# Loads of the first samples' cache pages issued one stage earlier, with ScalarE's exponential placed behind the copies and the bias strips issued first

## What was changed

- In the prompt's sparse layer the strips of group 0 are issued at the block's start, before the late weight loads, instead of after the early loads of group 1.
- The selection pages of sample 0 are loaded during the last group, into a room of the arena that lies over buffers of that stage (`pages_s[0]` at `base_nsa`), guarded by waits on their last readers. Before, they were loaded at the head of the sample part: five by SyncE, three by GpSimd.
- The compression pages of sample 1 are loaded in the last group too, into `pages_c[0]`, once sample 0's are in order. The two rooms of compression pages thereby swap their parity, and sample 1's pages are put in order before the first turn instead of in the middle of it.
- In ScalarE's turn the exponential of the compression branch comes behind all copies of transposed pairs, instead of between the second and the third pair of copies. TensorE's first half of the compression waits for seven (then eight) of the copies instead of eight.

```diff
-            dve.wait_ge(ld_cmp[j], (b - j) * 64 + 128)
+            dve.wait_ge(ld_cmp[j], landed)
...
+    pages_s = [arena.block[:, base_nsa:base_nsa + 4096].rearrange("p (t a c) -> p t a c", t=4, a=2)]
...
                 if not first:
                     sp.wait_ge(s_out.sem, s_out.at(i, 0))
-                strips(i)
+                    strips(i)
                 stores(i)
...
+            strips(0)
             late_loads(0, True)
             turn(0, first=True)
...
             load_pages(sp, 0, 0, pages_c[0], ld_cmp[0])
+            sp.wait_ge(q_ready.sem, q_ready.at(G, 0))
+            sp.wait_ge(z2_ready.sem, z2_ready.at(G, 0))
+            sp.wait_ge(ld_cells, G * 64)
+            sp.wait_ge(ld_dup, G * 64)
+            load_pages(sp, 0, 1, pages_s[0], ld_pg[0])
             sp.wait_ge(m_full.sem, m_full.at(G, 0))
             load_window(sp, 0, 0)
+            sp.wait_ge(ord_done.sem, 4)
+            load_pages(sp, 1, 0, pages_c[0], ld_cmp[0])
...
-                load_pages(sp, b, 1, pages_s[j], ld_pg[j], range(5) if isinstance(b, int) and b == 0 else range(8))
+                if not (isinstance(b, int) and b == 0):
+                    load_pages(sp, b, 1, pages_s[j], ld_pg[j])
...
-                    load_pages(sp, b + 1, 0, pages_c[1 - j], ld_cmp[1 - j])
+                    load_pages(sp, b + 1, 0, pages_c[j], ld_cmp[j])
...
             load(0, 0)
-            load_pages(sp, 1, 0, pages_c[1], ld_cmp[1])
             load(1, 1)
-            sp.wait_ge(ord_done.sem, ord_done.at(1, 0))
-            load_pages(sp, 2, 0, pages_c[0], ld_cmp[0])
+            load_pages(sp, 2, 0, pages_c[1], ld_cmp[1])
...
         def _(pool):
-            load_pages(pool, 0, 1, pages_s[0], ld_pp, range(5, 8))
...
-                    pe.wait_ge(tk_out.sem, tk_out.at(b, 8))
+                    pe.wait_ge(tk_out.sem, tk_out.at(b, 7 + t))
...
-                if more and not first:
-                    for n in range(2, 4):
+                if more:
+                    if first:
+                        act.wait_ge(h_full.sem, h_full.at(b, 2))
+                    for n in range(0 if first else 2, 8):
                         kv_out_of(b + 1, n)
                 act.wait_ge(c_ready.sem, c_ready.at(b, 1))
                 nc.scalar.activation(s_row[0:NH, S_CMP:S_CMP + NCS], s_row[0:NH, S_CMP:S_CMP + NCS], ACT.Exp,
                                      bias=stat[0:NH, 0:1], accum_out=stat[0:NH, 1:2]).then_inc(c_exp.sem, 1)
-                if more:
-                    if first:
-                        act.wait_ge(h_full.sem, h_full.at(b, 2))
-                    for n in range(0 if first else 4, 8):
-                        kv_out_of(b + 1, n)
                 act.wait_ge(w_ready.sem, w_ready.at(b, 1))
...
-                if first:
-                    for t in range(4):
-                        order_pairs(dve, b + 1, 1 - j, t)
...
-                        order_pairs(dve, b + 2, j, t)
+                        order_pairs(dve, b + 2, 1 - j, t, (b + 5) * 64 if j else (b + 2) * 64)
...
+            for t in range(4):
+                order_pairs(dve, 1, 0, t, 256)
             turn(0, 0, first=True)
```

More of the change, by code:

```diff
@@ L1192, in _build, with order_pairs @@
         ("ord_done", 4), ("tk_full", 8), ("tk_out", 8), ("h_full", 2), ("h_out", 2)))
-    def order_pairs(dve, b, j, t):
+    def order_pairs(dve, b, j, t, landed):
         if t == 0:
-            dve.wait_ge(ld_cmp[j], (b - j) * 64 + 128)
+            dve.wait_ge(ld_cmp[j], landed)
             if not (isinstance(b, int) and b == 0):
@@ L1971, in turn @@
                         for t in {0: (0, 1), 4: (2,), 7: (3,)}[k]:
-                            order_pairs(dve, 0, 0, t)
+                            order_pairs(dve, 0, 0, t, 128)
                 s.turn(i)
@@ L1985, in _build @@
     free_semaphores()
-    arena.at = base_smp
+    arena.at = base_nsa + 4096
     arena.size = top_nsa - 7168
@@ L1990, in _build @@
     o2_ld = [sem("o2_ld0"), sem("o2_ld1")]
-    pages_s = [take(4 * 2 * 512).rearrange("p (t a c) -> p t a c", t=4, a=2) for _ in range(2)]
+    pages_s.append(take(4 * 2 * 512).rearrange("p (t a c) -> p t a c", t=4, a=2))
     pages_c.append(take(4 * 2 * 512).rearrange("p (t a c) -> p t a c", t=4, a=2))
@@ L2018, in _build @@
     S_SEL, S_NEWS, S_WIN, S_NEWW, S_CMP = 0, SKEYS - 1, SKEYS, SKEYS + WKEYS - 1, SKEYS + WKEYS
-    ld_bias, ld_pp, ld_res = sem("ld_bias"), sem("ld_pp"), sem("ld_res")
+    ld_bias, ld_res = sem("ld_bias"), sem("ld_res")
     NLD = 16 * 11
@@ L2228, in ld_of @@
             def ld_of(b, j):
-                return (b - j) * (NLD // 2) + NLD - (0 if j else 16 * 3)
+                return (b - j) * (NLD // 2) + NLD
             nc.tensor.matmul(psum[:, 7, 0:KT * NB], const("swap"), qsm.rearrange("p k b -> p (k b)"),
                              start=True, stop=True).then_inc(swap_full, 1)
-            pe.wait_ge(ld_pp, 16 * 3)
             turn_keys(0, 0, 0, 6)
```

## The program it belongs to

```python
def compress(k, pe, w1, w2, n_blocks):
    idx = jnp.arange(n_blocks)[:, None] * CMP_STRIDE + jnp.arange(CMP_BLOCK)[None, :]
    blk = k[:, idx] + pe[:, None, :]
    flat = blk.transpose(0, 1, 3, 2, 4).reshape(bsz, n_blocks, NSA_N_KV, CMP_BLOCK * NSA_HEAD_DIM)
    return jax.nn.silu(flat @ w1) @ w2

# nsa_mix, for each query block
kc = compress(kv_full[:, :, 0], pe[0], w1[0], w2[0], nc)
vc = compress(kv_full[:, :, 1], pe[1], w1[1], w2[1], nc)
s_c = einsum('bqgrd,bcgd->bgrqc', qg, kc) + tab[:, :, rel_bucket(dist_c)]
p_c = masked_softmax(s_c, dist_c >= 0);  o_c = einsum('bgrqc,bcgd->bqgrd', p_c, vc)
imp = einsum('bgrqc,cs->bgqs', p_c, overlap)
top_val, top_idx = lax.top_k(imp, k_top)              # which blocks the selected branch sees
p_s = masked_softmax(s_s, ok_s);  o_s = einsum(...)   # selected branch
p_w = masked_softmax(s_w, ok_w);  o_w = einsum(...)   # window branch
```

## Baseline

| | before |
|---|---|
| median of three runs | 1637.56 us |
| profiled execution | 1640.26 us, span 1638.7 us |
| TensorE matmul busy | 1435.7 us (88%) |
| TensorE weight load busy | 1110.7 us (68%) |
| VectorE busy | 803.4 us (49%) |
| ScalarE busy | 527.7 us (32%) |
| GpSimd busy | 109.0 us (7%) |
| mean granted TensorE clock | 0.922 |

### One profiled run, no edit

The page is one execution under the profiler, slowest core; times in us unless marked ns, Lnnn a source line. Parts: engine busy times, 40 slices in busy tenths (PEclk is TensorE's granted clock), DMA queues, the critical chain, the costliest instruction groups (busy, mean ns, idle before and its releaser), DMA issues. The chain is left out here.

```text
span 1638.7 us, 22851 instructions
## 1 busy us (share of the span) xinstructions
PE 1435.7 (88%) x7770; PEld 1110.7 (68%) x7770; DVE 803.4 (49%) x1992; ACT 527.7 (32%) x969; POOL 109.0 (7%) x150
## 2 busy tenths in 40 slices
PE   6989989999998789898998998998784798999496
PEld 2867777887777578686667766776452666667285
DVE  2138667766776201432582674574553455445312
ACT  4234244244424110111333233233342344444102
POOL 0011121112211000010000000000000000000000
PEclk7989999999999899898998998998787899999698
DMA  6076355555644280034106205202303845654211
GB/s 175 4 212 200 107 186 181 172 165 183 183 140 146 81 231 27 26 86 113 61 14 143 65 1 130 90 0 55 88 1 75 211 133 161 175 129 131 64 52 52
DMA packets 145095, 182.24 MB, mean 111 GB/s; under 512 B 46996, under 2 KB 108876, under 8 KB 144668
## 3 DMA queue, kind: packets, MB, share of 16 engines
q1 hardware_dynamic: 133416, 140.53, 29.9%
q0 software_dynamic: 11584, 40.57, 8.9%
HBM read 158.93 MB, written 26.52 MB: 113 GB/s over the span
## 5 line engine op out<-in xcount | busy, mean ns | idle before, releaser
L275 PE MATMUL psum<-arena 128*128 128x260 f32 x1536 | 352.9, 387 | 7.4 <-DMA arena<-in_ssd_w_in 7.4
L275 PEld LDWEIGHTS psum<-arena 128*128 128x128 f32 x1536 | 290.6, 191 | 56.2 <-DMA arena<-in_ssd_w_in 7.8
L328 PE MATMUL psum<-arena 128*128 128x128 f32 (+10 forms) x1372 | 196.2, 287 | 118.5 <-DVE arena L1948 31.8
L328 PEld LDWEIGHTS psum<-arena 128*128 128x128 f32 (+10 forms) x1372 | 152.9, 147 | 175.0 <-issue 70.9
L1581 PE MATMUL psum<-arena 128*128 128x260 f32 x1120 | 267.7, 394 | 3.8 <-PEq L191 2.5
L1581 PEld LDWEIGHTS psum<-arena 128*128 128x128 f32 x1120 | 212.3, 194 | 50.6 <-issue 11.8
L1077 PE MATMUL psum<-arena 128*128 128x260 f32 x656 | 149.8, 392 | 6.7 <-PEq L600 4.8
L1077 PEld LDWEIGHTS psum<-arena 128*128 128x128 f32 x656 | 128.1, 196 | 28.0 <-issue 7.5
L1217 PE MATMUL psum<-arena 128*128 128x252 f32 x512 | 130.0, 412 | 5.3 <-ACT arena L1212 5.3
L1821 ACT ACTIVATE arena<-arena 128x128 f32<-128x128 f32 (+3 forms) x128 | 71.9, 562 | 163.5 <-DVE arena L1965 158.6
L1872 DVE TENSOR_TENSOR arena<-psum,arena 128x260 f32<-128x260 f32 x100 | 42.8, 428 | 160.2 <-PE psum L1581 155.0
(11 more groups left out here) (274 smaller groups left out, 1634.4 us busy)
## 6 DMA issues: line engine op xcount, KB each, us to landing
arena<-in_cache_kv SPq DMA_DIRECT2D x125, 256.0 KB, 4.7
arena<-in_ssd_w_in SPq DMA_DIRECT2D x16, 1024.0 KB, 5.4
arena<-in_nsa_w_in SPq DMA_DIRECT2D x16, 1024.0 KB, 5.1
arena<-scr_rows POOLq DMA_DIRECT2D x16, 520.0 KB, 6.7
arena<-in_ssd_w_in SPq DMA_DIRECT2D x16, 512.0 KB, 5.4
arena<-scr_rows POOLq DMA_DIRECT2D x8, 1024.0 KB, 6.4
arena<-in_state_ssm POOLq DMA_DIRECT2D x16, 512.0 KB
arena<-scr_bc SPq DMA_DIRECT2D x16, 512.0 KB, 4.2
```

The source lines that it names most:

```text
L275: mm = nc.tensor.matmul(psum[:, b + h, 0:HALF], w[:, k, n % 2 * P:(n % 2 + 1) * P], xn[:, k, h * HALF:(h + 1) * HALF], start=(k == 0), sto ...
L328: return nc.tensor.transpose(out, in_, ident[0:k, 0:k])
```

## Expected

The prediction took TensorE to bound the kernel, busy nearly all the time where the change acts, and added up its gaps: about 7, 8.5, 5 and 11 us, in sum 31 to 32 us, so about 1606 us, range 1595 to 1617.

## Measured

Change in run time: -3.1%.

The kernel after the change took 1586.12 us, median of four runs (1583.14 to 1596.24), against 1640.22 us (1628.37 to 1643.79) for the kernel before in the same comparison. The ratio is 0.9693 with a 95% interval of 0.9625 to 0.9761, which is about 50 us less (39 to 62 us); the two medians lie 54 us apart. The profiled execution took 1583.14 us.

The account below looks back on a forecast made before the run.

Parts of the forecast that it names:

- The exponential behind the copies: Later sample turns: exponential and table load no longer hold the last transposes; about 1.8 us in each of six turns, 11 us.
- The forecast danger: Sample turns: the softmax behind the later exponential could become TensorE's wait, costing up to the 11 us and leaving 1617.
- The strips first: Sparse layer's group 0: TensorE's 6.98 us wait for the bias strips goes when they are issued first; about 7 us.
- The head of the sample part and the ordering: Sample part's head: idle before first transposes shrinks, about 8.5 us; first turn: VectorE's ordering of sample 1's pages, about 5 us.
- the small rows: Head of the sample part: bias rows and two small rows of new values, fetched behind GpSimd's memsets, land near 1259.5.
- The page loads in the last group: Last group: moved loads find DMA engines nearly idle; opposite case, with the exponential's delay, about 1642 us; slower by over 1% 0.01.

## Review

### Why the prediction was wrong

The prediction was 1606 us with a range of 1595 to 1617 us; the kernel took 1586.12 us, by the ratio 50 us less than before where 31 to 32 us were forecast. The main cause: the waits of TensorE for ScalarE's copies and for the bias strips had cost 1.6 to 2.1 times their idle time, because the granted clock fell from 2.4 to 1.2 GHz with them and the work behind them ran slower. Filling the waits for ScalarE's copies with three unused matmuls per turn, with everything else as before, made the kernel faster by 0.5% (ratio 0.9949, 0.9913 to 0.9985) and a turn of the sample part 2.0 us shorter. The prediction added up gaps and took the work behind them at the length it had; that step failed. The places and their signs were all as forecast. A smaller part of the excess isn't the clock: a landing estimated too late and a further wait for VectorE, together about 4 us, told below.

- **The exponential behind the copies.** Forecast: 1.8 us in each of six turns, 11 us. With this part alone the kernel took 1618.56 us against 1640.19 us, 21 us less (ratio 0.9871, 0.9831 to 0.9912). A turn went from 34.4 to 30.6 us: 1.8 us of idle time, just the forecast, and 2.0 us because TensorE's busy time fell from 31.9 to 29.9 us as the clock of the turn went from 0.93 to 0.95 up to 1.00. The row was there to be read: sixteen compression matmuls took 5.36 us right behind waits of 1.60 and 0.81 us, at a grant of 0.67 and then 0.50, and the prediction quoted the 5.36 us as cover for the exponential and didn't ask why they took so long. At the full clock they take 3.68 us. The forecast danger, that the later softmax becomes the next wait, didn't arise: 0.7 us of a turn are left idle. The change also moves the exponential of the first turn; no run has that by itself.
- **The strips first.** Forecast: 7 us. In the profile with the strips alone the first group fell from 125.5 to 114.4 us, 11.1 us: 6.7 us of idle time and 4.4 us of busy time. With the wait kept and filled with unused matmuls the group took 121.7 us, so 3.9 us come from the clock by itself; measured from the shortest unchanged first group of any profile, 124.3 us, the two numbers are 9.8 and 2.6 us. The total with the strips alone was 9 us less (ratio 0.9944, 0.9918 to 0.9969).
- **The head of the sample part and the ordering.** Forecast: 8.5 and 5 us, 13.5 us. Measured between the block's first load and the third sample's window load: 70.6 to 51.4 us, 19.2 us. From the block's first matmul to its first transposes it took 3.0 us instead of 14.1 us, 11 us gained. The prediction had the small rows land 5 us after the block's first issue; they let TensorE go on 3.05 us after it, which is most of the missing 2.5 us. The bias rows took 7.9 us from issue to use behind the pages and 2.45 us with no page ahead of them. From there to the transposes of the next sample it took 9.3 us instead of 16.4 us, 7.1 us gained: the wait of 5.05 us for the ordering, and 2.0 us in the transposes themselves. Of the latter 1.4 us are a wait for VectorE, which has its bias rows in hand sooner (1.55 us before, 0.19 us after); the first eight matmuls take 1.57 us instead of 1.94 us. Those next transposes and copies took 5.8 us instead of 7.6 us, 1.8 us gained at a clock of 1.00 instead of 0.58. No run filled these waits, so the clock's share here is read from the trace only. With only the page loads moved the kernel took 1621.20 us against 1640.19 us (ratio 0.9877, 0.9828 to 0.9926), and the same stretch took 52.3 us.
- **The page loads in the last group.** They were forecast to cost nothing there. With only the page loads moved the part from the third group's early loads to the sample block took 270.0 us, and with the whole change 262.9 us. In the five profiles whose loads stand where they were it took 263.7 to 268.5 us. No cost can be read from that.

The three parts alone gave 21, 20 and 9 us (each the distance of its ratio from 1, times 1640 us), 50 us together, and the whole gave 50 us: they add up, within intervals of 4 to 8 us on each part and 11 us on the whole. The two profiles differ by 57.2 us. About 5.7 us of that is in the second group and in the part from the third to the sample block, where no wait was taken away and where the clock wanders between runs (128.6 to 133.2 us for the same second group); it is not put down to the change.

The Trainium skill, "TensorE: Matmul & The Clock Gate", section "A second HAM failure mode: psum-queue depth-cycling", says of another kernel that short idle times between groups of matmuls, when they come often enough, make the clock swing between its two levels. The trace agrees in kind: waits of 0.28, 1.60 and 0.81 us around transposes of 1.17 and 1.15 us came before the fall of the grant to 0.50 in the kernel before, and 0.28, 0.21 and 0.20 us before none with the exponential moved.

### What to carry to other kernels

When a wait of TensorE is priced, read the granted clock in short stretches behind it: here the work behind the waits of a turn (1.8 us) ran 2.0 us longer and the work behind a wait of 7 us some 4 us longer, so taking the wait away was worth 1.6 to 2.1 times what the wait shows. A stretch of TensorE that takes longer than the same one elsewhere (5.36 against 3.68 us) is a sign of it. Where a wait can't be removed, unused matmuls in it can pay for themselves: they took 2 us off a turn of 34 us in the profile and about 8 us off the kernel, though in two of eight runs nothing was left of that. In the wait for the strips they gave nothing that the total shows (ratio 0.9982, 0.9951 to 1.0013).

### What the runs showed of the hardware

- The clock fell behind waits that were each short. TensorE had worked 1.70 us of the 4 us before, with waits of 0.28, 1.60 and 0.81 us, and then had a grant of 0.67 and 0.50 in the two stretches of 2 us behind.
- It is not certain in a single case: of 20 turns with the waits as they were, 19 had a clock of 0.93 to 0.96. One, with the usual 2.7 us of idle time, kept 1.00 and took 32.2 us, where its neighbour, with the same code, took 34.6 us at 0.95.
- A load of 100 KB issued behind pages of 256 KB each, with the DMA engines busy for 0.95 to 1.14 of the time, took 7.9 us until its reader ran, and 2.45 us with nothing ahead.
